# Summing the squares of an RMS norm on TensorE tile by tile instead of on VectorE

### What is the reference?

```python
def rms_norm(x, g):
    xf = x.astype(jnp.float32)
    y = xf * lax.rsqrt(jnp.mean(xf * xf, axis=-1, keepdims=True) + NORM_EPS)
    return (y * g.astype(jnp.float32)).astype(x.dtype)

for i in range(DEPTH):                       # DEPTH = 2
    h = h + mix(rms_norm(h, norm_mix[i]))    # i = 0: gated DeltaNet, i = 1: S5
    h = h + squared_relu_mlp(rms_norm(h, norm_mlp[i]), mlp_w_up[i], mlp_w_down[i])
    gate = jax.nn.sigmoid(rms_norm(h, norm_ple[i]) @ ple_w_gate[i])
    h = h + gate * (p[i] @ ple_w_proj[i])
return rms_norm(h, norm_final)
```

### Which lines change?

Each squared tile is now summed over its partitions by a matmul of its own, and the 16 results of a norm add up in bank F (`start` with tile 0, `stop` with tile 15). `norm_add` is gone. Squares go to the two halves of `sqb` in turn. On TensorE the matmul for a tile stands behind q = 1 of the next chunk, inside the product, and waits for `squared`, the semaphore that ScalarE's square raises. The matmul of tile 15 stands where the only one stood.

```diff
-        def norm_feed_scalar(eng, k, tile, gain, updated):
+        def norm_feed_scalar(eng, k, tile, par, gain, updated):
             eng.wait_ge(S("h_updated"), updated)
-            first = isinstance(tile, int) and tile == 0
-            eng.wait_ge(S("sq_summed"), tile + (KT * k + (2 if first else 1)))
-            eng.activation(sqb[:, 0 if first else 1, :], h[:, span(tile, 1), :], ACT.Square).then_inc(S("squared"), 1)
+            eng.wait_ge(S("sq_summed"), tile + (KT * k + 1))
+            eng.activation(sqb[:, par, :], h[:, span(tile, 1), :], ACT.Square).then_inc(S("squared"), 1)
...
-        def norm_add(eng, k, tile):
-
-            if isinstance(tile, int) and tile == 0:
-                return
+        def norm_sum(eng, k, tile, par):
+
             eng.wait_ge(S("squared"), tile + (KT * k + 1))
-            eng.wait_ge(S("sq_summed"), tile + (KT * k + 1))
-            eng.tensor_tensor(sqb[:, 0, :], sqb[:, 0, :], sqb[:, 1, :], ALU.add).then_inc(S("sq_summed"), 1)
-
-        def norm_sum(eng, k):
-
-            eng.wait_ge(S("sq_summed"), KT * (k + 1) + 1)
-            eng.matmul(F[:, 0:NT], ones, sqb[:, 0, :], start=True, stop=True).then_inc(S("sq_summed"), 1)
+            fixed = isinstance(tile, int)
+            eng.matmul(F[:, 0:NT], ones, sqb[:, par, :], start=fixed and tile == 0,
+                       stop=fixed and tile == KT - 1).then_inc(S("sq_summed"), 1)
...
                             if q == 1 and name in norm_of and j == 0 and isinstance(i, int):
-                                norm_sum(pe, norm_of[name])
+                                norm_sum(pe, norm_of[name], KT - 1, 1)
+                            if q == 1 and name in feeds:
+                                if name[:3] == "ple" and not (isinstance(i, int) and j == 0):
+                                    norm_sum(pe, feeds[name][0], i * 4 + (j - 1), (j + 1) % 2)
+                                if name[:3] != "ple" and j % 2 == 0 and not (isinstance(i, int) and j == 0):
+                                    norm_sum(pe, feeds[name][0], i * 2 + (j // 2 - 1), (j // 2 + 1) % 2)
...
                 if name in feeds and feeds[name][1] is not None and (name != "s5out" or j % 2):
                     norm_lo(ve, feeds[name][0], i * 2 + j // 2, feeds[name][1])
-                    norm_add(ve, feeds[name][0], i * 2 + j // 2)
-                if name[:3] == "ple" and not (isinstance(i, int) and i * 4 + j < 2):
-                    norm_add(ve, feeds[name][0], i * 4 + (j - 1))
```

More of the change, by code:

```diff
@@ L905, in _ @@
                     product_round(i)
-            norm_sum(pe, K_FINAL)
+            norm_sum(pe, K_FINAL, KT - 1, 1)
             for g in range(8):
@@ L1202, in tile_post @@
                     tile = i * 4 + j if name[:3] == "ple" else i * 2 + j // 2
-                    norm_feed_scalar(se, k, tile, gain, tile + (2 + h_done[name]))
+                    norm_feed_scalar(se, k, tile, j % 2 if name[:3] == "ple" else j // 2, gain, tile + (2 + h_done[name]))
             def unit_out(v):
@@ L1997, in _ @@
                 if name == "s5in":
-                    norm_add(ve, norm_of[name], KT - 1)
                     with ve.Fori(0, KT // 2) as i:
@@ L2030, in _ @@
                             tile_post(name, rounds - 1, j, j if tiles == 4 else j // 2)
-            norm_add(ve, K_FINAL, KT - 1)
             ve.wait_ge(S("h_updated"), 1 + H_FINAL)
```

### What did one profiled run look like?

One profiled execution on the slowest core, in us unless ns is written; L12 is line 12 of the kernel. 1 busy time (PEld: TensorE's weight loads), 2 busy tenths in 40 slices (PEclk: granted clock), 3 DMA queues, 4 the chain that ended last, 5 costly groups with the idle time before them and its releaser, 6 DMA issues.

```text
span 3430.8 us, 62196 instructions
## 1 busy us (share of the span) xinstructions
PE 3218.4 (94%) x19134; PEld 2818.7 (82%) x19134; DVE 2285.8 (67%) x4217; ACT 1695.3 (49%) x3583; POOL 830.2 (24%) x1362
## 2 busy tenths in 40 slices
PE   5999999999989999999999987767999999999987
PEld 5898898989878888888888776666888888888875
DVE  4677777777755787668877656664667745775555
ACT  4556656565644555445555443222555544454443
POOL 0000000000010498888888503552000000000000
PEclk7999999999999999999999998777999999999998
DMA  4444444444457777777777666665766677666744
GB/s 126 120 113 128 109 120 128 114 116 113 126 148 191 196 207 202 210 203 202 200 203 203 175 165 168 172 184 144 189 181 184 185 184 184 186 192 183 187 124 119
DMA packets 1061824, 564.78 MB, mean 165 GB/s; under 512 B 59537, under 2 KB 1049745, under 8 KB 1061233
## 3 DMA queue, kind: packets, MB, share of 16 engines
q1 hardware_dynamic: 1024704, 515.47, 56.0%
q0 software_dynamic: 8368, 25.51, 2.6%
q10 hardware_dynamic: 28672, 22.81, 2.1%
HBM read 532.49 MB, written 31.23 MB: 164 GB/s over the span
## 4 chain that ended last, share of the span: by engine, by line
PE 78%; DVE 8%; DMA 7%; issue 3%; ACT 2%; SPq 1%; DVEq 0%; ACTq 0%
PE bank L287 43%; PE bank L288 21%; PE bank L639 5%; DVE w_lo L275 4%; DMA raw<-in_ple_w_gate_dram 3%; DMA u_scratch<-u 2%; ACT w_hi L269 1%; DMA uf<-u_scratch 1%; PE bank L814 1%; PE bank L637 1%; DVE tiles L1868 1%; DVE normed L1880 1%; DVE tiles L302 1%; PE bank L700 0%; PE bank L713 0%
## 5 line engine op out<-in xcount | busy, mean ns | idle before, releaser
L287 PE MATMUL bank<-act,w_hi 128*128 128x512 f32 x4352 | 1604.1, 410 | 51.8 <-DVE w_lo L275 40.4
L275 DVE TENSOR_TENSOR w_lo<-raw,w_hi 128x512 fp32r<-128x512 f32 x1856 | 1315.5, 759 | 235.6 <-ACT w_hi L269 223.0
L288 PE MATMUL bank<-act,w_lo 128*128 128x256 f32 x4352 | 1226.5, 282 | 0.0
L269 ACT ACTIVATE w_hi<-raw 128x512 fp32r<-128x512 f32 x1856 | 1040.3, 619 | 156.8 <-PE bank L288 64.8
L287 PE MATMUL bank<-mid,w_hi 128*128 128x512 f32 x3072 | 1087.8, 399 | 22.7 <-DVE mid L1882 14.2
L287 PEld LDWEIGHTS bank<-act,w_hi 128*128 128x128 f32 x4352 | 831.7, 191 | 256.0 <-DVE w_lo L275 52.7
L288 PE MATMUL bank<-mid,w_lo 128*128 128x256 f32 x3072 | 861.3, 280 | 0.0
L288 PEld LDWEIGHTS bank<-act,w_lo 128*128 128x128 f32 x4352 | 834.2, 192 | 4.0 <-issue 3.8
L287 PEld LDWEIGHTS bank<-mid,w_hi 128*128 128x128 f32 x3072 | 582.1, 189 | 163.8 <-DVE mid L1882 15.4
L288 PEld LDWEIGHTS bank<-mid,w_lo 128*128 128x128 f32 x3072 | 584.5, 190 | 0.0
L297 ACT ACTIVATE tiles<-bank 128x256 f32<-128x256 f32 x384 | 145.9, 380 | 594.8 <-PE bank L288 591.3
(11 more groups left out here) (311 smaller groups left out, 3070.6 us busy)
## 6 DMA issues: line engine op xcount, KB each, us to landing
raw<-in_mlp_w_up_dram SPq DMA_DIRECT2D x128, 1024.0 KB, 6.5
raw<-in_mlp_w_down_dram SPq DMA_DIRECT2D x128, 1024.0 KB, 6.0
raw<-in_gdn_w_in_dram SPq DMA_DIRECT2D x96, 1024.0 KB, 5.8
raw<-in_gdn_w_out_dram SPq DMA_DIRECT2D x32, 1024.0 KB, 6.2
raw<-in_ple_w_gate_dram SPq DMA_DIRECT2D x32, 1024.0 KB, 6.0
raw<-in_s_w_out_dram SPq DMA_DIRECT2D x32, 1024.0 KB, 6.7
raw<-in_s_w_in_dram SPq DMA_DIRECT2D x16, 1024.0 KB, 9.4
c_scratch<-c_pow ACTq DMA_DIRECT2D x32, 256.0 KB, 4.3
```

Of the source, the lines that this page charges most:

```text
L269: eng.activation(w_hi[par][:, c], raw[slot][:, c], ACT.Copy).then_inc(S("hi_ready"), 1)
L275: eng.tensor_tensor(w_lo[par][:, c], raw[slot][:, c], w_hi[par][:, c].bitcast(F32), ALU.subtract).then_inc(S("lo_ready"), 1)
L287: eng.matmul(a[:, :], w_hi[par][:, w], rhs[:, k0 + kt, :], start=(k0 + kt == 0), stop=False)
L288: mm = eng.matmul(a[:, 0:NT], w_lo[par][:, w], rhs[:, k0 + kt, 0:NT], start=False, stop=(k0 + kt == kend - 1))
```

### How long did it take before?

| | |
|---|---|
| median of the runs | 3434.38 us |
| the profiled execution: its own time | 3432.45 us |
| its span, first to last instruction | 3430.8 us |
| TensorE (PE) busy | 3218.4 us, 94% |
| VectorE (DVE) busy | 2285.8 us, 67% |
| ScalarE (ACT) busy | 1695.3 us, 49% |
| granted TensorE clock, mean | 0.961 of full speed |

### What was expected?

TensorE bounds gout, down01, down11 and s5out; in ple0 and ple1 a loop of waits around the 1 MB load sets the pace. 19.4 + 15.0 + 36.0 - 5.6 = +64.8 us, so 3499 us; 8-in-10 range 3468 to 3518.

### Did it help?

Slower: a run takes 1.7% more time than it did.

The changed kernel took 3494.49 us (median of four runs, 3471.04 to 3499.39) against 3433.41 us before: a ratio of 1.0168 (95% interval 1.0143 to 1.0192), 61 us slower. The profiled execution took 3491.89 us with a span of 3490.2 us.

The account below looks back on a forecast made before the run.

Parts of the forecast that it names:

- the likeliest case: Whole kernel: the forecast itself, +64.8 us to 3499 us, with its own range of 3487 to 3511; chance 0.70.
- The matmul costs 0.43 us in a stream: gout, down01, down11: the square is in time, so each added matmul costs only 0.43 us; 3 x 15 x 0.43 = 19.4 us.
- The removed adds are worth nothing: VectorE: removing 90 adds gains 0; upper bound 38 us if VectorE set the pace.
- s5out: In s5out each of 15 tiles costs 1.00 us: 15.0 us, of it 6.5 matmuls and 8.5 waits and restarts.
- ple: ple0, ple1: a 1.85 us wait makes each two-chunk turn 2.40 us longer, 17.4 us; 7.5 turns a phase, 36.0 us together.
- the first rival: Whole kernel: no waits in mid-chunk, only the matmuls' cost, +26.8 us, 3461 us; chance 0.14 together with a fourth rival.
- The norms' ends: Gained at the norms' ends: 1.8 us after gout, 1.5 + 1.5 after s5out, 0.8 after ple0 and ple1; sum 5.6 us.
- rival 2: ple turns: the new waits bring TensorE's clock down once a turn, 15 turns losing about 1.6 us each, +24: 3523 us; chance 0.12.

Follow-up runs that it names:

- the doubling: The changed kernel with each matmul of ones given twice, the second result into the unused half of bank F: 3528.58 us, ratio 1.0290.
- the two versions with early loads: 1 MB load issued ahead of the projection's wait in ple0, ple1: kernel before, 3389.20 us; changed kernel with matmuls moved behind their finished squares, 3422.41 us.
- Early loads alone: The changed kernel with the 1 MB load issued ahead of the projection's wait in ple0 and ple1, matmuls not moved: 3436.92 us, ratio 1.0016.
- the two versions with late places: Changed kernel, matmuls moved behind the next projection (ple) or q = 2 (s5out): 3443.58 us; also with 1 MB load ahead of projection's wait: 3422.41 us.

### Why the prediction held, point by point

Forecast 3499 us, measured 3494.49, inside the likeliest case's own range. The mechanism held; of the terms, the one for the ple phases was 6 us too large.

- *The matmul costs 0.43 us in a stream*: shown by gout, down01 and down11 (+4.4, +6.7 and +6.6 for 15 each, against 6.45; gout's mean is lowered by the pitch of two traces) and by the doubling. *The removed adds are worth nothing*: shown by e.g. down11, where only the matmul's price appears, and by the two versions with early loads, of which the one with TensorE's sums at late places is 33 us slower than the one with VectorE's adds.
- *s5out*: the sum was 15 times 1.00. The 15 distances from L288 to L288 around a new matmul add up to 20.6 us in place of 15 times 0.353: 15.3, as forecast. The waits were 0.31 to 0.43 against 0.46 forecast, and the first two tiles show none. That the whole phase grew by 13.4 only comes from the pitch, which was lower in half of its tiles than before (last section).
- *ple*: a wait of 1.85 forecast, 1.71 measured; turns of 17.4 forecast, 17.24 and 17.56 in the rows above. The sum took 7.5 turns of 2.40 in a phase, 36.0 us for both; the phases grew by 14.7 and 15.3, 30.0 us. In ple1 the seven turns from the first projection to the fifteenth took 105.2 us before and 120.8 with the change (first traces): 2.2 a turn, and seven of them. In the middle of the phase the long wait is 1.70 to 1.75 us, near its start and end only 1.41 to 1.43. I also forecast some 30 waits in the ple phases; inside the chunks there are 18, since in the second chunk of a turn the square is often there. That a turn pays for one chunk alone is borne out by the second trace: there the other chunk's wait in ple1 reaches 1.12 us, and the turns still take 17.0 to 17.5.
- *The cause of the wait in ple*: I put the late half copy into the sum, but took in the first rival that the square could not come 1.85 us earlier. Early loads alone made it so (7.2 us a chunk instead of 8.7). So the square can come earlier, but only if the loads do, and this change leaves them alone.
- *The norms' ends*: TensorE's rows of the changed kernel, behind gout and behind s5out (compare):

```profile
1166.14 0.28 PE L288 MATMUL bank<-act,w_lo 128*128 128x256 f32 x1
1166.26 0.59 PE L330 MATMUL bank<-sqb,consts 128*128 128x256 f32 x2
...
1166.92 0.28 PE L288 MATMUL bank<-act,w_lo 128*128 128x256 f32 x1
...
2590.97 0.28 PE L288 MATMUL bank<-act,w_lo 128*128 128x256 f32 x1
2591.55 0.70 PE L330 MATMUL bank<-sqb,consts 128*128 128x256 f32 x2 [0.31 <-ACT sqb L311]
...
2592.32 0.28 PE L288 MATMUL bank<-act,w_lo 128*128 128x256 f32 x1
```

From L288 to L288 it is 0.78 behind gout instead of 2.59, 1.8 less, and 1.35 behind s5out instead of 2.84, 1.5 less, both as forecast. The fall of the clock behind s5out is gone too:

```profile
2594.00:2596.00 2.00, 2.00 (x13) 1.74 (x13) 1.26 (x3) 1.98 (x3) 0.00 (x0) 1.00 0.00 0
2596.00:2598.00 2.00, 2.00 (x14) 1.74 (x13) 1.97 (x2) 0.05 (x1) 0.00 (x0) 1.00 0.55 161
```

The whole chunk, from its first L288 to its last, takes 6.25 us instead of 9.21 in the first trace of the kernel before: 3.0, as forecast. Half of that was luck of the trace: in the third trace of the kernel before the same wait of 1.79 us (1.80 in the second, with a fall) brought no fall of the clock (1.00 behind it), and the chunk took 7.79 us.

```profile
2558.28 0.70 PE L338 MATMUL bank<-sqb,consts 128*128 128x256 f32 x2 [1.79 <-DVE sqb L333]
...
2559.00:2561.00 2.00, 2.00 (x13) 1.73 (x13) 1.63 (x3) 1.97 (x3) 0.00 (x0) 1.00 0.05 11
2561.00:2563.00 2.00, 2.00 (x13) 1.72 (x12) 1.93 (x2) 0.38 (x1) 0.00 (x0) 1.00 0.34 100
```

For the two ple ends the changed and the unchanged traces don't resolve 0.4 us. In the times by phase these gains can't be seen at all: the stretches that hold them (gout to down01, and layer 1) are as long as before, within their scatter.

- *The total*: 19.7 by rows for the three full phases, 15.3 for s5out and 30.0 for the ple phases, less the 4.8 gained, make 60, and 61 were measured. The forecast had 64.8: the ple term was 6.0 too large, and small errors the other way (0.3, 0.3 and 0.8) made up for a part of it, by chance.

- *The clock* (rival 2): it did not fall in the ple turns. The window of ple1 has 0.99, with the dip behind 3465 in it; up to 3465 it is 1.00, with seven waits of 1.41 to 1.75 us, one in each turn. The prediction puts its wait of 1.85 between the one that left the clock up (1.53) and the one that brought it down, but that one was 1.79 (2555.24 to 2557.03), so 1.85 lay above both, and the rival was stronger than it was made to look. What came was at most 1.75, which does lie between; and since 1.79 brought the clock down in the first two traces of the kernel before and not in the third, no line between the lengths can be read from this. The Trainium skill ("TensorE: Matmul & The Clock Gate", section "HAM oscillation — how this bites in real kernels") tells of a loop whose waits for a DMA, some 3 to 5 us, throttle TensorE again in every pass. The waits here are shorter than those, and the prediction's "just this" went too far.

Not tried: a half copy ahead of the split on ScalarE, which would part the two causes of the wait in ple with the loads left late.

### What carries over to other kernels?

Moving a small sum from an engine with room to the engine that is full costs its whole stream price, and a wait that it brings into the middle of the full engine's work can cost more than the work: here 50 of 61 us were the place, and 11 the matmuls less what they saved. Before a new wait is put in, follow the awaited value back through the queue of every engine, also past instructions that wait for something of their own. And where no engine is full, look for the loop: one load queued behind a wait that it did not need was worth 43 us.

### What did the runs show of the hardware?

The pitch, the distance from one L287/L288 pair to the next in a full stream, has two levels at the same granted clock of 1.00. The same stretch of s5out, eight pairs: kernel before, third trace, then the changed kernel, second trace:

```profile
2430.06 0.28 PE L288 MATMUL bank<-mid,w_lo 128*128 128x256 f32 x1
...
2432.89 0.28 PE L288 MATMUL bank<-mid,w_lo 128*128 128x256 f32 x1
```

```profile
2429.78 0.27 PE L288 MATMUL bank<-mid,w_lo 128*128 128x256 f32 x1
...
2432.55 0.27 PE L288 MATMUL bank<-mid,w_lo 128*128 128x256 f32 x1
```

2.83 and 2.77 us, 0.354 and 0.346 for a pair, both with a granted clock of 1.00 in just these windows. gout of the kernel before ran at the fast level in the first trace and at the slow one in the other two (166.8 and 169.7 us), with the same program. s5out ran at the slow level in all three traces of the kernel before, but at the fast one in the two versions with late places, which is why they show 3.4 us for 15 matmuls of 0.43.

Within one execution s5out of the kernel before, a stream without a wait, kept 0.353 for all of its 480 pairs in each of the three traces; in gout the new matmuls, which wait for nothing, left the level as it was. In s5out of the changed kernel, where TensorE waits once in nearly every tile, it changes between tiles. Two tiles of the first trace, eight pairs each, 2.82 and 2.77 us, again with the clock at 1.00:

```profile
2470.57 0.28 PE L288 MATMUL bank<-mid,w_lo 128*128 128x256 f32 x1
...
2473.39 0.28 PE L288 MATMUL bank<-mid,w_lo 128*128 128x256 f32 x1
...
2494.54 0.28 PE L288 MATMUL bank<-mid,w_lo 128*128 128x256 f32 x1
...
2497.31 0.28 PE L288 MATMUL bank<-mid,w_lo 128*128 128x256 f32 x1
```

So in these two phases the level changed only behind a wait. In down01 it also changes where no wait is on record, so an interruption is not the whole cause, and what chooses the level stays open. It makes 2.9 us in gout and 3.1 in s5out, about half the price of the matmuls there; so a phase is compared over several traces, and a matmul's price is taken from its own rows.
